# Where the memory attention's value products of a head stand in TensorE's order, and which bank they fill

## The chip, the cores and the metric

The kernel runs on one core of a Trainium2 chip. The metric is the device time of one execution in microseconds (us), the median of several runs.

## The reference, cut to what matters

One layer with four branches over 2048 positions of width 1024. All branches start from one wide projection `x @ w_in`; each is multiplied by a SiLU of its own gate columns, projected back to width 1024, gated and added; an output projection and a layer norm end the layer. The change touches only the fourth branch, attention over a memory of 256 rows with four heads of 128:

```python
def memory_cross_attention(q, mem, w_mem_kv):
    kv = mem @ w_mem_kv
    k = kv[..., :XA_WIDTH].reshape(b, m, XA_HEADS, XA_HEAD_DIM)
    v = kv[..., XA_WIDTH:].reshape(b, m, XA_HEADS, XA_HEAD_DIM)
    qh = q.reshape(b, s, XA_HEADS, XA_HEAD_DIM)
    scores = jnp.einsum('bshd,bmhd->bhsm', qh, k) / math.sqrt(XA_HEAD_DIM)
    p = jax.nn.softmax(scores, axis=-1)
    out = jnp.einsum('bhsm,bmhd->bshd', p, v)
    return out.reshape(b, s, XA_WIDTH)
...
y_xa = memory_cross_attention(q_xa, mem, w_mem_kv) * jax.nn.silu(g_xa)
```

## The kernel before

The sequence is worked off in two halves of 1024 positions; a half has two chunks, c = 0 and 1, of 512. Every fp32 product is made of three passes over operands split into a high and a low part (`pass3`).

The projection `x @ w_in` is made in 36 *pairs* of weight tiles for each half. A pair is fourteen *pieces*, numbered 0 to 13, of six products of 512 columns each, 84 in all, into the banks J0 to J2. It is a scheme with seven products for eight, so that sums of weights must be made first: GpSimd (POOL) makes the sums SR and the low parts WLS, ScalarE (ACT) the high parts WHS, WH1, WH2, and VectorE (DVE) the low parts WL1 and WL2. ACT copies a bank out (`shared`), DVE adds the other banks to it (`summed`, four of a pair, after pieces 5, 9, 11 and 13). Each engine runs its own written-out list: for every pair its share of each piece, and behind (on TensorE: ahead of) a piece whatever stands under that number in a dictionary of *hooks*. An engine works through its list in order, and a wait holds all that stands behind it.

The memory attention of a half runs over four pairs XA0+0 to XA0+3, one for each head, and the first pair of the following merge, M3. The queries of head h come out of pair XA0+h. What is done for a head h, with its lines:

- ACT and DVE split the queries into XQH (line 1555) and XQL (line 2120), behind DVE's second `summed` of the pair.
- TensorE makes `memory_scores(h)` (line 1033) behind pair XA0+h: 24 products of 256 columns, chunk 0 into the banks Z0 and Z1, chunk 1 into ACC and OB.
- in the next pair DVE takes the maxima (`memory_max`, line 2101), ACT the exponentials (line 1564), DVE normalises the rows and turns them by 32x32 squares (`memory_norm`, lines 2109 to 2115); SP moves the squares through HBM and back (`move_blocks`, lines 636 and 642); ACT and DVE split the result into PTH (line 1575) and PTL (line 2130, `memory_turned`).
- TensorE makes `memory_values(h)` (line 1046), 6 products of 512 columns for each chunk, both into the bank OB (`BR[1][0]` is ACC, `BR[1][1]` is OB; chunk c goes to `BR[1][c]`), and DVE multiplies them by the gate (`memory_output`, line 2140).

TensorE's order before is pair XA0+h, then the values of head h-1, then the scores of head h:

```python
for h in range(HEADS):
    pair(g0 + XA0 + h)
    if h:
        memory_values(half, h - 1)
    memory_scores(half, h)
merge(half, 3, {13: lambda: memory_values(half, HEADS - 1)})
```

The values of chunk 0 and the scores of chunk 1 share ACC and OB, so that the scores of chunk 1 wait until DVE has read the values of the head before (`wait_if(pe, y_f, ...)`, line 1038). On DVE the hooks of these pairs are, behind the pieces named: 1 maxima, 3 norm, 5 SiLU, 9 `memory_turned`, 10 `memory_queries` (XQL), 13 `memory_output`.

Of the kernel before, what the change touches and what calls it, by code (L numbers as in the profile page):

```python
# [18 lines left out]
NC = T // C  # L19
KD = D // P  # L20
HEADS = 4
# [20 lines left out]
SQUARE = 32  # L42
GROUPS = P // SQUARE
# [46 lines left out]
def wait_if(engine, semaphore, count):  # L90
    if count > 0:
        engine.wait_ge(semaphore, count)
# [83 lines left out]
def build(nc, xt, xrow, memt, w8, w4, wgate, wpool, prm, cst, ln_g, ln_b, out):  # L176
    with ExitStack() as ctx:
# [132 lines left out]
        BR = [[Z0, Z1], [ACC, OB]]  # L310
# [58 lines left out]
        def y_count(half, n, h=KB):  # L369

            return half * NB * KB * NC + (n * KB + h) * NC
# [43 lines left out]
        def by_tile(keys):  # L415

            return keys.rearrange("p (b g r) -> p b g r", g=GROUPS, b=MEM // P)

        def as_moved(c):

            return PR[c][:].rearrange("p t m -> p (t m)").rearrange("p (n b q) -> p n b q", b=MEM // P, q=SQUARE)
# [31 lines left out]
        def _(sp):  # L453
# [158 lines left out]
            def load_memory_keys(half, h):  # L612

                if h:
                    sp.wait_ge(sc_done, 4 * (half * HEADS + h))
                else:
                    sp.wait_ge(gates_done, 2 * HEADS * (half + 1))
                for i in range(2):
                    sp.dma_start(KM[i][:].bitcast(F32), km_keep[i, :, h * MEM:(h + 1) * MEM]).then_inc(km_back, 16)
# [24 lines left out]
            def merge(half, n):  # L644
                g0 = half * PAIRS + (M0, M1, M2, M3)[n]

                def first_sums():
                    if n == 2:
                        sp.wait_ge(y_f, y_count(half, 2))
                    elif n == 3:  # L650
                        sp.wait_ge(xo_done, NC * HEADS * (half + 1))
                    if n:
                        load_merged(half, n, 0)
                        load_merged(half, n, 1)

                if n:
                    def first_weights():
                        if n == 1:
                            sp.wait_ge(mix_done, HEADS * (half + 1))
                        elif n == 2:  # L660
                            sp.wait_ge(xc_f, HEADS * (half + 1))
                        else:
                            sp.wait_ge(sc_done, 4 * HEADS * (half + 1))
                        load_b(half, n, 0)
                    hooks = {8: first_weights}
                    if n == 3:
                        hooks[3] = lambda: move_blocks(half, HEADS - 1)
                    if n == 2:
                        hooks[5] = lambda: order_gates(half, HEADS - 1)
                    pair(g0, hooks)  # L670
                pair(g0 + 1, {7: first_sums, 9: lambda: load_b(half, n, 1)}, 0 if n else BESIDE)
                pair(g0 + 2, {4: lambda: exchange(half, n, 0), 9: lambda: load_b(half, n, 2)})
                if n == 2:
                    load_memory_keys(half, 0)
                if n < NB - 1:
                    pair(g0 + 3, {4: lambda: exchange(half, n, 2), 9: lambda: load_b(half, n, 3)})
                    exchange(half, n, 4)
                    exchange(half, n, 6)
                    return

                def load_out(ks, made):

                    for k in ks:
                        sp.wait_ge(pr_done, PRODUCTS * (g0 + 3) + made)
                        sp.dma_start(OR[k][:], w8[WO0 + k]).then_inc(big_raw[k], 16)

                def merged_back():
                    for f in range(KEPT):
                        wait_kept(sp, half, NB - 1, f)
                        sp.dma_start(MERGED[:, f, :], pk_m[f]).then_inc(m_back, 16)  # L690

                sp.wait_ge(s_raw, 4 * (g0 + 4))
                sp.wait_ge(a_lo, g0 + 4)
                sp.wait_ge(t_lo, g0 + 3)
                load_out((0,), 0)

                def second_slot():
                    sp.wait_ge(t_lo, g0 + 4)
                    load_out((1,), 0)

                pair(g0 + 3, {2: second_slot, 3: lambda: load_b(half, n, 3), 4: lambda: exchange(half, n, 2),
                              5: lambda: load_out((2, 3), 3), 7: lambda: load_out((4, 5), 4),
                              11: lambda: load_out((6, 7), 6), 12: merged_back})
                load_merged(half, n, 6)
                load_merged(half, n, 7)
# [44 lines left out]
            for half in range(HALVES):  # L750
# [15 lines left out]
                for n, first in enumerate((POOL0, LRU0, XA0)):  # L766
                    for h in range(HEADS):
                        hooks = {}
                        if n == 1:
                            hooks = {5: lambda: (load_gate_weights(half, h), h and order_gates(half, h - 1))}  # L770
                        if n == 2 and not h:
                            hooks = {5: lambda: load_memory_values(half, h)}
                        elif n == 2:
                            hooks = {0: lambda: load_memory_keys(half, h), 3: lambda: move_blocks(half, h - 1),
                                     13: lambda: load_memory_values(half, h)}
                        pair(g0 + first + h, hooks)
                    merge(half, n + 1)

# [34 lines left out]
        def _(pe):  # L813
# [215 lines left out]
            def memory_scores(half, h):  # L1029
                hh = half * HEADS + h  # L1030
                pe.wait_ge(km_back, 32 * (hh + 1))
                pe.wait_ge(xq_lo, hh + 1)
                if h == 0:
                    pe.wait_ge(mu_done, f_count(half, 2))
                wait_if(pe, ex_done, 4 * NC * hh)
                for c in range(NC):
                    if c:
                        wait_if(pe, y_f, y_count(half, 3, h))
                    for t in range(C // P):
                        q = slice(c * C + t * P, c * C + (t + 1) * P)  # L1040
                        to = BR[c][t // 2][:, (t % 2) * MEM:(t % 2 + 1) * MEM]
                        mm = pass3(to, (XQH[:, q], XQL[:, q]), (KM[0][:], KM[1][:]), True)
                        if t % 2:
                            mm.then_inc(sc_done, 1)

            def memory_values(half, h):
                hh = half * HEADS + h
                pe.wait_ge(vm_back, 32 * (hh + 1))
                for c in range(NC):
                    pe.wait_ge(pt_done, NC * hh + c + 1)  # L1050
                    for m in range(MEM // P):
                        mm = pass3(BR[1][c][:], (VM[0][:, m, :], VM[1][:, m, :]), (PTH[c][:, m, :], PTL[c][:, m, :]), m == 0)
                    mm.then_inc(xo_done, 1)

            for half in range(HALVES):
# [14 lines left out]
                    pair(g0 + LRU0 + h, {5: lambda: gates(half, h - 1)} if h else {})  # L1070
                merge(half, 2, {5: lambda: gates(half, HEADS - 1)})

                for h in range(HEADS):
                    pair(g0 + XA0 + h)
                    if h:
                        memory_values(half, h - 1)
                    memory_scores(half, h)
                merge(half, 3, {13: lambda: memory_values(half, HEADS - 1)})


                def part_of(t, part, ks):
# [599 lines left out]
        def _(dve):  # L1681
# [448 lines left out]
                    V_.tensor_tensor(as_product(PTL[c]), as_moved(c), as_product(PTH[c]).bitcast(F32), ALU.subtract  # L2130
                                     ).then_inc(pt_done, 1)

            def memory_output(half, h):
                hh = half * HEADS + h
                for c in range(NC):
                    dve.wait_ge(xo_done, NC * hh + c + 1)
                    dve.wait_ge(sil, (half * NB + 3) * KB + h + 1)
                    y = Y[h][:, c * C:(c + 1) * C].rearrange("p (t i q) -> p i t q", i=GROUPS, q=SQUARE)
                    made = BR[1][c].rearrange("p (i t q) -> p i t q", i=GROUPS, q=SQUARE)
                    V_.tensor_tensor(y, made, y, ALU.mult).then_inc(y_f, 1)  # L2140


# [38 lines left out]
            for half in range(HALVES):  # L2181
# [57 lines left out]

                def hooks_of(h):  # L2240

                    return {1: lambda: memory_max(half, h), 3: lambda: memory_norm(half, h),
                            5: lambda: silu(half, 3, h, AG[h % 2][:]), 9: lambda: memory_turned(half, h),
                            13: lambda: memory_output(half, h)}

                for h in range(HEADS):
                    hooks = hooks_of(h - 1) if h else {}
                    hooks[10] = lambda: memory_queries(half, h)
                    pair(g0 + XA0 + h, hooks)
                merge(half, 3, hooks_of(HEADS - 1))  # L2250

                rest_rows(half, 0, slice(6, 8), 2)
                rest_rows(half, 1, slice(0, 8), 3)
# [288 lines left out]
```

## Time and profile before

| | us |
|---|---|
| median of 3 runs | 2305.55 |
| lowest and highest | 2305.26, 2305.99 |
| the profiled execution's own time | 2303.36 |
| its span | 2301.6 |
| TensorE busy in the span | 2283.5 |
| VectorE, GpSimd, ScalarE busy | 1441.2, 1224.2, 1060.4 |

TensorE's clock was granted at full speed throughout. The profile's page gives shares of busy time and the chain of work that ended last. A timeline row is: start in us from the span's start, duration in us, engine, line, operation, output <- inputs, shape, count of instructions merged into the row, and in square brackets the idle time of the engine just before with what ended it. TensorE's products overlap: one is shown with some 0.39 us, but the next may start 0.227 us after it, so that pace and waits are read from starts.

### The profile page before, as it was taken

The page shows a single profiled execution, that of the slowest core. Times are in us where ns is not written, and L with a number is a line of the kernel's source. Part 1 is how long each engine was busy: PE and PEld are TensorE (multiplying, and loading weights), DVE is VectorE, ACT ScalarE, POOL GpSimd, SP SyncE. Part 2 cuts the span into 40 slices and gives each one's busy share as a digit, 9 for nine tenths or more (in the row PEclk, how much of TensorE's full clock was granted, in tenths as well). Part 3 has the DMA queues.
Part 4 walks back from the last instruction along what each step waited for, and adds up shares of the span by engine and source line. Part 5 has one row for each costly group of instructions (what it writes and reads, how often), then busy time and mean ns, then how long its engine had stood idle before and what let it go on. Part 6 is the DMA issues. An engine that isn't in the chain of part 4 may idle for free.

```text
span 2301.6 us, 29983 instructions
## 1 busy us (share of the span) xinstructions
PE 2283.5 (99%) x10824; PEld 1887.2 (82%) x10824; DVE 1441.2 (63%) x1658; ACT 1060.4 (46%) x1627; POOL 1224.2 (53%) x847
## 2 busy tenths in 40 slices
PE   9999999999999999999999999999999999999998
PEld 6888888888878888888888888888888778878887
DVE  7555552763486477468877777723844595486476
ACT  5555542342484255332576676632342683355220
POOL 1666653864456355435476566644763556345341
PEclk9999999999999999999999999999999999999999
DMA  6544422124343344373344544322133334354442
GB/s 234 188 158 156 145 75 96 55 83 133 108 112 124 133 126 141 109 278 143 107 159 139 166 154 130 118 95 75 55 123 135 85 99 146 128 144 126 145 166 83
DMA packets 114419, 297.84 MB, mean 129 GB/s; under 512 B 11232, under 2 KB 41056, under 8 KB 113248
## 3 DMA queue, kind: packets, MB, share of 16 engines
q1 hardware_dynamic: 112544, 290.68, 38.1%
q10 hardware_dynamic: 1728, 5.24, 0.7%
q8 instruction: 87, 1.43, 0.3%
q14 instruction: 60, 0.49, 0.1%
HBM read 216.19 MB, written 71.30 MB: 125 GB/s over the span
## 4 chain that ended last, share of the span: by engine, by line
PE 96%; issue 2%; DVE 2%; DMA 1%; ACT 0%; DVEq 0%; ACTq 0%
PE J L817 20%; PE J L819 20%; PE J L818 20%; PE AO L989 8%; PE ZZ L989 8%; PE AO L817 2%; PE AO L819 2%; PE AO L818 2%; PE ZZ L819 2%; PE ZZ L818 2%; PE ZZ L817 2%; PE AO L943 1%; PE JX L943 1%; PE ZZ L1024 1%; PE ZZ L912 1%
## 5 line engine op out<-in xcount | busy, mean ns | idle before, releaser
L2326 POOL TENSOR_TENSOR WLS<-SR,WHS 128x512 fp32r<-128x512 f32 x264 | 411.5, 1577 | 109.4 <-ACT WHS L1151 101.6
L817 PE MATMUL J<-XBH,WHS 128*128 128x512 f32 x1152 | 452.3, 393 | 0.0
L819 PE MATMUL J<-XBH,WLS 128*128 128x512 f32 x1152 | 449.1, 390 | 0.0
L818 PE MATMUL J<-XBL,WHS 128*128 128x512 f32 x1152 | 448.8, 390 | 0.0
L817 PE MATMUL J<-XBH,WH 128*128 128x512 f32 x864 | 340.0, 394 | 0.2
L819 PE MATMUL J<-XBH,WL 128*128 128x512 f32 x864 | 337.0, 390 | 0.0
L818 PE MATMUL J<-XBL,WH 128*128 128x512 f32 x864 | 336.7, 390 | 0.0
L2318 POOL TENSOR_TENSOR SR<-RAW 128x512 f32<-128x512 f32 x71 | 106.4, 1498 | 293.0 <-DMA RAW<-w 254.5
L819 PEld LDWEIGHTS J<-XBH,WLS 128*128 128x128 f32 x1152 | 216.3, 188 | 46.0
L817 PEld LDWEIGHTS J<-XBH,WHS 128*128 128x128 f32 x1152 | 216.4, 188 | 43.6 <-DVE XBL L1703 0.2
L818 PEld LDWEIGHTS J<-XBL,WHS 128*128 128x128 f32 x1152 | 216.4, 188 | 43.5 <-issue 0.2
L1736 DVE TENSOR_TENSOR ST<-J,ST 128x512 f32<-128x512 f32 x160 | 109.4, 685 | 210.9 <-PE J L819 169.4
L2375 POOL TENSOR_TENSOR REST<-REST,SHARE 128x512 f32<-128x512 f32 (+3 forms) x160 | 165.6, 1038 | 119.2 <-DVE REST L1891 116.7
L2392 POOL TENSOR_TENSOR BL<-BRAW,BH 128x512 fp32r<-128x512 f32 x64 | 89.3, 1400 | 220.2 <-ACT BH L1419 220.0
L817 PEld LDWEIGHTS J<-XBH,WH 128*128 128x128 f32 x864 | 162.3, 188 | 39.3 <-issue 7.3
L1151 ACT CAST WHS<-SR 128x1024 fp32r<-128x1024 f32 x144 | 151.3, 1051 | 92.3 <-POOL SR L2318 91.0
L819 PEld LDWEIGHTS J<-XBH,WL 128*128 128x128 f32 x864 | 162.2, 188 | 34.7
L818 PEld LDWEIGHTS J<-XBL,WH 128*128 128x128 f32 x864 | 162.3, 188 | 31.7 <-issue 0.2
L2318 POOL TENSOR_TENSOR SR<-SR,RAW 128x512 f32<-128x512 f32 x71 | 104.5, 1471 | 110.1 <-PE J L819 107.3
L1233 ACT COPY ST<-J 128x512 f32<-128x512 f32 x160 | 93.9, 589 | 126.0 <-PE J L819 125.0
L1891 DVE TENSOR_TENSOR_SCAN REST<-KEEP,REST,ZZ 128x513 f32<-128x513 f32 x96 | 122.7, 1278 | 25.7 <-ACT SHARE L1361 24.6
L2318 POOL TENSOR_TENSOR SR<-RAW,SR 128x512 f32<-128x512 f32 x71 | 100.7, 1418 | 49.0 <-PE J L819 48.2
(298 smaller groups left out, 4751.2 us busy)
## 6 DMA issues: line engine op xcount, KB each, us to landing
RAW<-w SPq DMA_DIRECT2D x144, 512.0 KB, 3.7
pk_m<-MB SPq DMA_DIRECT2D x56, 512.0 KB, 5.1
MB<-pk_m SPq DMA_DIRECT2D x48, 512.0 KB, 4.1
KC<-pk_k SPq DMA_DIRECT2D x40, 512.0 KB, 5.3
VC<-pk_v SPq DMA_DIRECT2D x40, 512.0 KB, 4.4
BRAW<-w SPq DMA_DIRECT2D x64, 256.0 KB, 5.1
XRAW<-xt SPq DMA_DIRECT2D x8, 1024.0 KB, 13.2
pk_v<-STL SPq DMA_DIRECT2D x16, 512.0 KB, 5.0
```

The costliest lines, as they stand in the source:

```text
L817: nc.tensor.matmul(to, wh, xh, start=first, stop=True, skip_group_check=True)
L818: nc.tensor.matmul(to, wh, xl, start=False, stop=True, skip_group_check=True)
L819: return nc.tensor.matmul(to, wl, xh, start=False, stop=True, skip_group_check=True)
L989: mm = nc.tensor.matmul(BR[p][c][:], w[p][:, k, :], y[k][:, c * C:(c + 1) * C], start=(k == 0 and m == 0), stop=(k == KB - 1 and m == 2))
L1151: nc.scalar.copy(WHS[:, k, :], SR[:, k, :]).then_inc(w_hi, 1)
L1233: nc.scalar.copy(dest(g)[p][:, c * C:(c + 1) * C], J[(g + bank) % 2][:]).then_inc(cp_done, 1)
L1736: V_.tensor_tensor(d, bank[:], d, ALU.add).then_inc(ad_done, 1)
L1891: V_.tensor_tensor_scan(REST[:, j, 0:n + 1], KEEP[:, gs % 2, 0:n + 1], ZB[gs % 2][:, 0:1].broadcast_to([P, n + 1]), 1.0 if diag else REST[ ...
L2318: G_.tensor_tensor(SR[:, 4 * j:4 * j + 4], a, b, op).then_inc(s_raw, 1)
L2326: low = G_.tensor_tensor(WLS[:, k, :], SR[:, k, :], WHS[:, k, :].bitcast(F32), ALU.subtract)
L2375: G_.tensor_tensor(w, w, SHARE[gs % 2][:, 0:n], ALU.mult).then_inc(w_done, 1)
L2392: G_.tensor_tensor(BL[f % 2][:], BRAW[f % 2][:], BH[f % 2][:].bitcast(F32), ALU.subtract).then_inc(b_lo, 1)
```

## The change

A head's values are no longer made behind the next pair. Those of heads 0 to 2 are made inside the pair after that, chunk 0 ahead of piece 1 and chunk 1 ahead of piece 5, into the bank JX, which nothing else uses in this stage; the scores follow their own pair directly. The last head's values stay ahead of piece 13 of the pair M3, chunk 0 into JX and chunk 1 into ACC. On TensorE the wait ahead of the scores' second chunk is gone, and the values wait until DVE has read what was in their bank. On DVE `memory_output` goes, chunk by chunk, behind pieces 2 and 4 of the pair that makes the values, and XQL is made ahead of `memory_turned`, both behind piece 10. On SP the load of a head's values VM goes from piece 13 of its own pair to piece 6 of the next, behind the moves of the squares.

```diff
+        def values_bank(h, c):
+            return ACC if c and h + 1 == HEADS else JX
@@ SP
                     if n == 3:
                         hooks[3] = lambda: move_blocks(half, HEADS - 1)
+                        hooks[6] = lambda: load_memory_values(half, HEADS - 1)
...
-                            hooks = {0: lambda: load_memory_keys(half, h), 3: lambda: move_blocks(half, h - 1),
-                                     13: lambda: load_memory_values(half, h)}
+                            hooks = {0: lambda: load_memory_keys(half, h), 3: lambda: move_blocks(half, h - 1)}
+                            if h > 1:
+                                hooks[6] = lambda: load_memory_values(half, h - 1)
@@ TensorE, memory_scores
                 for c in range(NC):
-                    if c:
-                        wait_if(pe, y_f, y_count(half, 3, h))
@@ TensorE, memory_values
-            def memory_values(half, h):
+            def memory_values(half, h, chunks):
                 pe.wait_ge(vm_back, 32 * (hh + 1))
-                for c in range(NC):
+                for c in chunks:
                     pe.wait_ge(pt_done, NC * hh + c + 1)
+                    if h or c:
+                        pe.wait_ge(y_f, y_count(half, 3, h) + (c if h + 1 < HEADS else 0))
                     for m in range(MEM // P):
-                        mm = pass3(BR[1][c][:], ...)
+                        mm = pass3(values_bank(h, c)[:], ...)
@@ TensorE, the stage
+                def earlier_values(h):
+                    return {1: lambda: memory_values(half, h, (0,)), 5: lambda: memory_values(half, h, (1,))}
                 for h in range(HEADS):
-                    pair(g0 + XA0 + h)
-                    if h:
-                        memory_values(half, h - 1)
+                    pair(g0 + XA0 + h, earlier_values(h - 2) if h > 1 else {})
                     memory_scores(half, h)
-                merge(half, 3, {13: lambda: memory_values(half, HEADS - 1)})
+                hooks = earlier_values(HEADS - 2)
+                hooks[13] = lambda: memory_values(half, HEADS - 1, range(NC))
+                merge(half, 3, hooks)
@@ VectorE, memory_output
-                    made = BR[1][c].rearrange(...)
+                    made = values_bank(h, c)[:].rearrange(...)
@@ VectorE, the stage
-                    return {1: lambda: memory_max(half, h), 3: lambda: memory_norm(half, h),
-                            5: lambda: silu(half, 3, h, AG[h % 2][:]), 9: lambda: memory_turned(half, h),
-                            13: lambda: memory_output(half, h)}
+                    hooks = {1: lambda: memory_max(half, h), 3: lambda: memory_norm(half, h),
+                             5: lambda: silu(half, 3, h, AG[h % 2][:]), 10: lambda: memory_turned(half, h)}
+                    if h:
+                        hooks[2] = lambda: memory_output(half, h - 1, (0,))
+                        hooks[4] = lambda: memory_output(half, h - 1, (1,))
+                    return hooks
                 for h in range(HEADS):
                     hooks = hooks_of(h - 1) if h else {}
-                    hooks[10] = lambda: memory_queries(half, h)
+                    hooks[10] = lambda: (memory_queries(half, h), h and memory_turned(half, h - 1))
                     pair(g0 + XA0 + h, hooks)
-                merge(half, 3, hooks_of(HEADS - 1))
+                hooks = hooks_of(HEADS - 1)
+                hooks[13] = lambda: memory_output(half, HEADS - 1, range(NC))
+                merge(half, 3, hooks)
```

## Rows read from the trace of the kernel before

**Rows 1.** The page, chain that ended last: share of the span by engine.

```profile
PE 96%; issue 2%; DVE 2%; DMA 1%; ACT 0%; DVEq 0%; ACTq 0%
```

**Rows 2.** Waits of TensorE: engine, line, waited for, us in total, times, longest.

```profile
PE AO L817 <- DVE Y L2140: 2.9, 6, 0.7
PE AO L817 <- DVE PTL L2130: 2.6, 5, 0.5
```

**Rows 3.** TensorE's timeline, first half: pair XA0+0, its scores, starts of three pairs.

```profile
793.05 0.39 PE L817 MATMUL J<-XBH,WH 128*128 128x512 f32 x1
...
812.10 0.28 PE L817 MATMUL ZZ<-KM,XQH 128*128 128x256 f32 x1
...
814.97 0.40 PE L817 MATMUL J<-XBH,WH 128*128 128x512 f32 x1
...
841.24 0.40 PE L817 MATMUL J<-XBH,WH 128*128 128x512 f32 x1
...
867.58 0.40 PE L817 MATMUL J<-XBH,WH 128*128 128x512 f32 x1
...
893.92 0.40 PE L817 MATMUL J<-XBH,WH 128*128 128x512 f32 x1
```

**Rows 4.** TensorE's timeline, the last head's values in M3: first product.

```profile
911.62 0.39 PE L817 MATMUL AO<-PTH,VM 128*128 128x512 f32 x1
```

**Rows 5.** TensorE's timeline behind pair XA0+2: the two waits there.

```profile
862.51 0.50 PE L817 MATMUL AO<-PTH,VM 128*128 128x512 f32 x1 [0.51 <-DVE PTL L2130]
...
866.04 0.39 PE L817 MATMUL AO<-KM,XQH 128*128 128x256 f32 x1 [0.45 <-DVE Y L2140]
```

**Rows 6.** VectorE's timeline, pair XA0+2 and into the next.

```profile
851.72 1.22 DVE L1803 SCALAR_TENSOR_TENSOR Y<-Y,AG 128x1024 f32<-128x1024 f32 x1 [1.30 <-ACT Y L1289]
852.87 2.31 DVE L1754 TENSOR_TENSOR WL<-RAW,WH 128x1024 fp32r<-128x1024 f32 x1
855.10 0.68 DVE L1736 TENSOR_TENSOR XQR<-J,XQR 128x512 f32<-128x512 f32 x1
857.91 4.54 DVE L2130 TENSOR_TENSOR PTL<-PR,PTH 128x1024 fp32r<-128x1024 f32 x2 [2.14 <-ACT PTH L1575]
862.39 1.21 DVE L2120 SCALAR_TENSOR_TENSOR XQL<-XQR,XQH 128x1024 fp32r<-128x1024 f32 x1
...
864.72 1.27 DVE L2140 TENSOR_TENSOR Y<-AO,Y 128x512 f32<-128x512 f32 x2
...
866.52 1.27 DVE L2101 TENSOR_REDUCE SM<-ZZ 128x2 f32<-128x512 f32 x2
...
869.84 0.18 DVE L2109 RECIPROCAL SM<-SM 128x4 f32<-128x4 f32 x1 [0.86 <-ACT PR L1564]
870.06 1.14 DVE L2111 TENSOR_SCALAR PR<-PR,SM 128x256 f32<-128x256 f32 x4
...
872.57 2.21 DVE L2111 TENSOR_SCALAR PR<-PR,SM 128x256 f32<-128x256 f32 x4
874.82 1.25 DVE L2115 STREAM_TRANSPOSE PB<-PR 128x1024 f32<-128x1024 f32 x1
```

**Rows 7.** ScalarE's timeline, same pair: the queries' high part.

```profile
855.81 1.06 ACT L1555 ACTIVATE XQH<-XQR 128x1024 fp32r<-128x1024 f32 x1 [0.63 <-DVE XQR L1736]
```

**Rows 8.** Line 2130 over the span: shortest, median, longest ns.

```profile
L2130 DVE TENSOR_TENSOR PTL<-PR,PTH x16: 1225/2305/2316, 831.6 to 2100.6; 128x1024 fp32r<-128x1024 f32 x16
```

**Rows 9.** Busy time in one period: us, PE, PEld, DVE, ACT, POOL; clock, DMA share, GB/s.

```profile
841.24:867.58 26.34, 25.38 (x122) 20.79 (x121) 21.89 (x29) 13.68 (x28) 12.61 (x8) 1.00 0.48 141
```

**Rows 10.** VectorE's timeline in M3: last turn and last low part of head 3.

```profile
901.15 1.25 DVE L2115 STREAM_TRANSPOSE PBL<-PR 128x1024 f32<-128x1024 f32 x1
...
911.38 1.26 DVE L2130 TENSOR_TENSOR PTL<-PR,PTH 128x1024 fp32r<-128x1024 f32 x1 [0.97 <-ACT PTH L1575]
```

**Rows 11.** SP's queue, same pair: the moves back of the squares, the load of VM.

```profile
850.24 4.31 SPq L642 DMA_DIRECT2D PR<-pk_t  x8
...
864.20 0.81 SPq L628 DMA_DIRECT2D VM<-vm_keep  x2
```

More of the change, by code:

```diff
@@ L1044, in memory_scores @@
                             mm.then_inc(sc_done, 1)
-            def memory_values(half, h):
+            def memory_values(half, h, chunks):
                 hh = half * HEADS + h
                 pe.wait_ge(vm_back, 32 * (hh + 1))
-                for c in range(NC):
+                for c in chunks:
                     pe.wait_ge(pt_done, NC * hh + c + 1)
+                    if h or c:
+                        pe.wait_ge(y_f, y_count(half, 3, h) + (c if h + 1 < HEADS else 0))
                     for m in range(MEM // P):
-                        mm = pass3(BR[1][c][:], (VM[0][:, m, :], VM[1][:, m, :]), (PTH[c][:, m, :], PTL[c][:, m, :]), m == 0)
+                        mm = pass3(values_bank(h, c)[:], (VM[0][:, m, :], VM[1][:, m, :]), (PTH[c][:, m, :], PTL[c][:, m, :]), m == 0)
                     mm.then_inc(xo_done, 1)
@@ L2131, in memory_turned, with memory_output @@
                                      ).then_inc(pt_done, 1)
-            def memory_output(half, h):
+            def memory_output(half, h, chunks):
                 hh = half * HEADS + h
-                for c in range(NC):
+                for c in chunks:
                     dve.wait_ge(xo_done, NC * hh + c + 1)
@@ L2138, in memory_output @@
                     y = Y[h][:, c * C:(c + 1) * C].rearrange("p (t i q) -> p i t q", i=GROUPS, q=SQUARE)
-                    made = BR[1][c].rearrange("p (i t q) -> p i t q", i=GROUPS, q=SQUARE)
+                    made = values_bank(h, c)[:].rearrange("p (i t q) -> p i t q", i=GROUPS, q=SQUARE)
                     V_.tensor_tensor(y, made, y, ALU.mult).then_inc(y_f, 1)
```

## The prediction

> **What bounds the kernel now.** I read the page's chain first: 96% of the span is TensorE [rows 1], so that only a change to TensorE's work, pace or waits can move the time. The change leaves its products as they are, number and shape; what it can win are waits. The view of TensorE's waits names two kinds at one place of the kernel [rows 2]: six waits for DVE's product Y of line 2140, 2.9 us, and five for PTL of line 2130, 2.6 us. Both lie behind pairs XA0+1 to XA0+3 of either half, as the timeline shows for one of them [rows 5]: the second chunk of the values waits for PTL, and two chunks later the scores' second chunk waits until DVE has emptied the bank.
>
> The view understates them, since products overlap: a product is drawn 0.39 us long while the next may start 0.227 us after it. So I price the waits from starts. Pair XA0+0 runs from 793.05 to 812.10, 19.05 us for 84 products, or 0.2268 each, and its 24 score products from there to 814.97, 2.87 us, both free of waits [rows 3]. A head's values are 12 products, 12 x 0.2268 = 2.72. A period of pair, values and scores is thus 19.05 + 2.72 + 2.87 = 24.64 us of work. The three periods of the first half, from start to start, take 26.27, 26.34 and 26.34 [rows 3]: 78.95 for 73.92, 5.03 too much. The second half repeats it with three periods of 26.33 on average. Together 2 x 5.03 = about 10.1 us, 0.44% of the kernel, is what the change can win at most.
>
> **Why the waits are there.** VectorE's order behind the pair's second sum (855.10) is PTL twice, XQL, two sums, Y twice, then the maxima [rows 6]. DVE waits 2.14 us for ScalarE's PTH before PTL, and PTL ends at 862.45; the bank's readers (864.72 on) come later still. TensorE ends its pair at 841.24 + 19.05 = 860.29 and needs all of this at once.
>
> **The change part by part.** I take a period with values in it, its pair starting at S, and give each engine's times from S. TensorE: piece 0 to 1.36, first values to 2.72, pieces 1 to 4 to 8.16, second values to 9.52, pieces 5 to 13 to 21.77, scores to 24.64.
>
> *XQL ahead of the scores.* It is now due at 21.77 at once, without values in between. Piece 9 ends at 16.32; DVE's sum started 0.26 behind it before (855.10 against 841.24 + 13.60) and takes 0.68 [rows 6], so 17.3; XQH starts 0.03 later and takes 1.06 [rows 7], 18.4; XQL takes 1.21 [rows 6], or 2.3 if it meets GpSimd as most PTL did (shortest 1225, median 2305 ns) [rows 8]: it ends at 19.6 to 20.7, 1.1 to 2.2 early. DVE now idles 1.1 us there for XQH; before it idled 2.14 for PTH.
>
> *PTL* (two, 2.45 to 4.6 us) follows and ends between 22.1 and 25.3, the first by 23.0. Due dates: first values of the next pair, S + 24.64 + 1.36 = 26.0, and second values, 32.8. That wait (2.6 us by the view) goes, and nothing takes its place.
>
> *Two sums* behind it were ahead of no wait before; they now end by 26.6. The earlier is due at the next pair's piece 2, 24.64 + 4.08 = 28.7: cover of 2.1 us or more.
>
> *Maxima, output, norm.* WL2 (0.6) follows the sums, and the maxima start at 0.4 to 2.6 behind the next pair's start; from their start to the norm's end it took 866.52 to 876.07, 9.55 us [rows 6], so that the norm ends at 9.9 to 12.2, some 11 in the middle. `memory_output` of chunk 0 (half of the 1.27 of two) falls into DVE's wait for the exponentials, 0.86 us [rows 6], so it costs the norm nothing or 0.1; it waits for the values, done at 2.72 + 0.28, which is earlier. Behind it on DVE are norm, output of chunk 1, four sums, SiLU. The bank JX is free by 5.6, due 8.16. The output of chunk 1 waits for TensorE until 9.8 at most, so it is hidden behind the norm. The first sum then ends by 13.3 and is due at piece 12, 19.04. The SiLU waits for ScalarE's tanh anyway (1.30 idle before it [rows 6]).
>
> *The wait on the bank.* The values are held for DVE's read of JX in place of the scores. Behind that wait stand ten pieces; but its due dates above leave 2.5 us.
>
> *SP.* VM's load, two issues of 0.81 us, leaves the place behind piece 12 and stands behind the eight moves of the squares (4.31 us) [rows 11], ahead of piece 12's weight load; it waits for values made by 9.52, when SP is still at the moves. SP then waits for nothing but the weight buffers, as before; VM is due a pair later. Only in M3 does it delay the branch weights, by 0.8 us; ScalarE splits these behind PTH, so zero.
>
> *M3.* The values of heads 2 and 3 are both in this pair. Before, from the end of DVE's last turn (902.40) to the start of the last PTL (911.38) it took 8.98 us, mostly the move through HBM [rows 10], and the values began at 911.62, without a wait [rows 4]. After: the norm's end at 9.9 to 12.2, plus 8.98, plus 1.25 to 2.3, is 20.1 to 23.5; the second chunk is due at 20.40 + 1.36 = 21.76. The wait is 0 to 1.7 us per half; from the middle, with the last PTL alone as here (1.26 [rows 10]), it is 11 + 8.98 + 1.26 = 21.2 and no wait; I take 0.25.
>
> *Changing over.* Two more changes of operand and bank per pair. No row shows JX in this place; J0 to J2 change every two pieces inside a clean 19.05 [rows 3]. Bounds zero and 0.05 for each of 14, 0.7; a gain is excluded, since a product can't start before its turn. I take 0.3.
>
> **The sum.** 10.1 - 2 x 0.25 - 0.3 = 9.3 us. Against the profiled execution's 2303.36 that is 2294.1; that execution lies 2.19 under the median of the runs, and so the prediction is 2305.55 - 9.3 = **2296.3 us**. The view of TensorE's waits lists, beside these two kinds [rows 2], only one at the start of the span and a few tenths, none of them between M3 and the end, so that the gain should pass to the end.
>
> **The rivals.** The thin place is DVE: 21.89 us busy in a period of 26.34 [rows 9]. In the new order it can't avoid 1.1 us for XQH and 0.2 for the exponentials, so that its round is 21.89 + 1.3 = 23.2 of 24.64. GpSimd is busy 12.61 us of it, and operations that met it went from 1.23 to 2.31 (PTL [rows 8]) or from 1.14 to 2.21 (four row scalings [rows 6]). The Trainium skill's page "SBUF — State Buffer", section "Who interferes with whom", says that a DVE instruction with two SBUF inputs contends with a GpSimd instruction that reads SBUF, and that whichever starts first blocks the other for its whole length. By that rule XQL, moved to where GpSimd subtracts, would be one of the long ones, which alone moves no end; the trace agrees, with PTL at 2305 against 1225.
>
> 1. *DVE is late by some.* Two more operations of a round meet GpSimd (XQL and the first four scalings): 23.2 + 2.2 = 25.4, 0.75 over. Three rounds less the 1.1 of margin at XQL leave 1.15, and M3 waits 1.7 + 0.75: 3.6 per half, 7.2 in all, and a gain of 2.9: 2302.7. Against it: these are places where before only some met it. 0.14.
> 2. *DVE becomes the bound (slower).* XQL, all scalings and the SiLU meet it: 23.2 + 3.3 = 26.5, 1.86 over the new period. Three rounds, 5.6 - 1.1 = 4.5, and M3 at 1.7 + 1.9 = 3.6: 8.1 per half, 16.2 against 10.1: 2305.55 + 6.1 = 2311.7. It is slower than before once a round passes 25.7 or so. Against it: GpSimd is idle half of the time. 0.07.
> 3. *M3 takes some back.* PTL of head 3 is late by its full 1.7 in both halves: 10.1 - 3.4 - 0.3 = 6.4: 2299.2. For it: the last turn is late by what the maxima are late. 0.11.
>
> **How the numbers follow.** The forecast has 0.68; its own range, with 0 to 0.7 for changing over and none to half of M3's wait, is 2295.5 to 2297.9. Upwards the range takes in rival 3 and the half of rival 1 that is nearer to the forecast, to 2301.5, so that some 0.14 is left out above; downwards, 10.1 without any loss and 0.7 for the slower first products behind a change of operands give 2294.7. What a measurement of this kernel can tell from no change is about 0.2%, 4.6 us, 2300.9. Faster than that: forecast and rival 3, 0.79. Same: rival 1, 0.14. Slower: rival 2, 0.07.
>
> **What would show it.** Right: no waits for PTL or Y on TensorE; three periods of 24.6 to 24.8 per half; XQL ending a microsecond or more before the pair; DVE idle for XQH some 1.1 us and for hardly anything else. Wrong: gaps ahead of the scores (XQL late: rival 1 or 2) with DVE's rounds over 24.64; a gap ahead of M3's last values (rival 3); gaps ahead of the values inside the pairs, which would mean that the bank comes free late; or a new wait behind M3, which would mean that something there was only just in time.

## The result, and the profile after

The changed kernel took 2293.92 us in the median (2293.61 to 2294.62) where the kernel before took 2305.41 (2305.02 to 2305.99): a ratio of 0.995, 95% interval 0.9933 to 0.9968, 11.5 us less. The forecast was 2296.3 with a range from 2294.7 to 2301.5: the direction was right, and the waits that it named went, but the measured time lies 0.8 us under the range. The profiled execution of after took 2293.96 us, 9.40 less than that of before (2303.36). These two differences, 11.5 and 9.4, are what the experiments had to explain.

The page's chain of after, shares of the span by engine, against [rows 1]:

```profile
PE 97%; DVE 1%; DMA 1%; issue 0%; DVEq 0%
```

The view of TensorE's waits in after (engine, line, waited for, us in total, times, longest), against [rows 2]:

```profile
PE AO L908 <- DMA MW<-w: 4.4, 1, 4.4
PE AO L823 <- DMA VC<-pk_v: 0.8, 3, 0.3
PE J L823 <- DVE WL L1764: 0.2, 1, 0.2
```

Both kinds of wait are gone, and none has come into the memory attention: what is listed lies at the start of the span and in the first branch of either half. TensorE's timeline in after, first half, the starts of the three pairs XA0+1 to XA0+3, of M3 and of the pair behind it, with the two chunks of head 1's values inside pair XA0+3; answers to [rows 3, 4]:

```profile
815.00 0.40 PE L823 MATMUL J<-XBH,WH 128*128 128x512 f32 x1
...
836.94 0.40 PE L823 MATMUL J<-XBH,WH 128*128 128x512 f32 x1
...
861.60 0.40 PE L823 MATMUL J<-XBH,WH 128*128 128x512 f32 x1
...
862.98 0.39 PE L823 MATMUL JX<-PTH,VM 128*128 128x512 f32 x1
...
869.78 0.39 PE L823 MATMUL JX<-PTH,VM 128*128 128x512 f32 x1
...
886.26 0.40 PE L823 MATMUL J<-XBH,WH 128*128 128x512 f32 x1
...
908.04 0.39 PE L823 MATMUL AO<-PTH,VM 128*128 128x512 f32 x1
...
910.76 0.39 PE L823 MATMUL J<-XBH,WH 128*128 128x512 f32 x1
```

A period with values is 24.66 us (836.94 to 861.60, and 861.60 to 886.26), where the forecast had 24.64 of work. From 815.00 to 910.76 it is 95.76, and the same stretch of before, from 814.97 to the start of the pair behind M3 at 915.70, is 100.73: 4.97 less. The second half gives 5.02. So in the two profiled executions this stage gives 9.99 us, of the 10.1 that the forecast held to be there. Their whole times differ by less, 9.40, mostly because the stretch from the pair behind M3 to the second half's pair XA0+0 took 1067.26 us in after and 1066.69 in before. Further executions of before took 1066.82 to 1067.83 for it, so this is scatter, and that 9.40 lies so near to the 9.3 of the forecast is chance.

VectorE's timeline in after, from the second sum of pair XA0+3 into M3, against [rows 6, 10]:

```profile
878.17 0.68 DVE L1746 TENSOR_TENSOR XQR<-J,XQR 128x512 f32<-128x512 f32 x1
879.98 2.08 DVE L2130 SCALAR_TENSOR_TENSOR XQL<-XQR,XQH 128x1024 fp32r<-128x1024 f32 x1 [1.13 <-ACT XQH L1565]
881.98 4.54 DVE L2140 TENSOR_TENSOR PTL<-PR,PTH 128x1024 fp32r<-128x1024 f32 x2
886.44 1.28 DVE L1746 TENSOR_TENSOR AG<-J,AG 128x512 f32<-128x512 f32 x2
...
888.37 1.28 DVE L2111 TENSOR_REDUCE SM<-ZZ 128x2 f32<-128x512 f32 x2
...
890.76 0.68 DVE L2150 TENSOR_TENSOR Y<-JX,Y 128x512 f32<-128x512 f32 x1
891.70 0.18 DVE L2119 RECIPROCAL SM<-SM 128x4 f32<-128x4 f32 x1 [0.27 <-ACT PR L1574]
...
894.43 1.18 DVE L2121 TENSOR_SCALAR PR<-PR,SM 128x256 f32<-128x256 f32 x4
895.65 1.25 DVE L2125 STREAM_TRANSPOSE PBL<-PR 128x1024 f32<-128x1024 f32 x1
896.82 0.65 DVE L2150 TENSOR_TENSOR Y<-JX,Y 128x512 f32<-128x512 f32 x1
...
903.97 1.31 DVE L2140 TENSOR_TENSOR PTL<-PR,PTH 128x1024 fp32r<-128x1024 f32 x1 [0.45 <-ACT PTH L1585]
905.75 1.77 DVE L2140 TENSOR_TENSOR PTL<-PR,PTH 128x1024 fp32r<-128x1024 f32 x1 [0.46 <-ACT PTH L1585]
```

XQL ends at 882.06, and the scores begin at 883.38: 1.3 us to spare. The output of chunk 0 (890.76) lies in the wait for the exponentials, of which 0.27 is left where it was 0.86. The last PTL ends at 907.52, and its values are due at 908.04: half a microsecond to spare.

### The profile page after: what moved, and what is told of

Its sections match the earlier page's. It is cut to its first block, busy times and chain, and to the rows that moved or that the text cites. A ratio compares the mean times of both kernels' runs of the same rounds, so it can differ in the third digit from the quotient of the medians.

```text
span 2292.2 us, 29991 instructions
## 1 busy us (share of the span) xinstructions
PE 2279.5 (99%) x10824; PEld 1886.8 (82%) x10824; DVE 1444.4 (63%) x1658; ACT 1060.2 (46%) x1627; POOL 1224.3 (53%) x847
## 4 chain that ended last, share of the span: by engine, by line
PE 97%; DVE 1%; DMA 1%; issue 0%; DVEq 0%
PE J L823 21%; PE J L825 21%; PE J L824 21%; PE ZZ L995 8%; PE AO L995 8%; PE ZZ L825 2%; PE ZZ L824 2%; PE ZZ L823 2%; PE AO L825 2%; PE AO L824 2%; PE AO L823 2%; PE AO L949 1%; PE JX L949 1%; PE ZZ L1030 1%; PE JX L825 1%; PE JX L823 1%
## 5 line engine op out<-in xcount | busy, mean ns | idle before, releaser
L2333 POOL TENSOR_TENSOR SR<-RAW 128x512 f32<-128x512 f32 x71 | 100.6, 1417 | 269.8 <-DMA RAW<-w 230.8
```

Source lines behind the costliest of these rows:

```text
L2333: G_.tensor_tensor(SR[:, 4 * j:4 * j + 4], a, b, op).then_inc(s_raw, 1)
```

## The experiments

### Both kernels again

No edit. The theory was that the profiled execution of before had been a short one by chance.

> The kernel before, unchanged. The sum of the prediction was made against a profiled execution of 2303.36 us, 2.19 under the median of the runs; with that execution as the start, 9.3 us less is 2294.1, and 2293.9 was measured. Theory A: that one execution was short by chance, in what lies outside the memory attention (the start with its loads, the attention part), so that another profiled execution of the same kernel comes out at 2305 to 2306, with the memory attention's three periods at 26.3 us each in either half and about 2 us more elsewhere. Theory B: the profiled execution of this kernel is always some 2 us shorter than the others: again 2303.4, and a median of 2305.4.

> The changed kernel, unchanged. Both theories of the offset have the three periods at 24.66 us. Theory A: its executions scatter as those of before do, by a microsecond or two, and the difference of the medians over many runs is nearer to the 10.0 us that the periods give than to the 11.5 first measured. Theory B, that something outside the memory attention also became shorter by 1.5 us: the difference stays at 11.5.

Before took 2306.36 in the median of eleven runs as `before_again`, and 2305.90 in 21 runs beside it, from 2304.15 to 2307.50; its profiled execution took 2306.36. After took 2294.09 (2293.95 to 2295.20). So the first profiled execution of before, 2303.36, was a short one, as theory A had it; but theory A looked for the rest outside the memory attention and would have the difference shrink to 10.0, and both fell: the difference is 11.8. A place where the two executions of before differ is seen on TensorE's timeline of `before_again`, in M3 of the first half:

```profile
895.11 0.40 PE L817 MATMUL J<-XBH,WH 128*128 128x512 f32 x1
...
915.21 0.50 PE L817 MATMUL AO<-PTH,VM 128*128 128x512 f32 x1 [0.88 <-DVE PTL L2130]
...
918.07 0.39 PE L817 MATMUL J<-XBH,WH 128*128 128x512 f32 x1
```

M3 is 22.96 us long here, 918.07 - 895.11, where it was 915.70 - 893.92 = 21.78 in the first execution: TensorE waits for the last head's last PTL. VectorE and GpSimd at this place in `before_again`, where GpSimd's row is the second of two subtractions:

```profile
912.82 2.34 DVE L2130 TENSOR_TENSOR PTL<-PR,PTH 128x1024 fp32r<-128x1024 f32 x1 [1.16 <-ACT PTH L1575]
```

```profile
912.78 1.30 POOL L2326 TENSOR_TENSOR WLS<-SR,WHS 128x512 fp32r<-128x512 f32 x1
```

And the same subtraction in the first execution of before, where that PTL started at 911.38 and took 1.26 us [rows 10]:

```profile
911.52 2.28 POOL L2326 TENSOR_TENSOR WLS<-SR,WHS 128x512 fp32r<-128x512 f32 x1
```

In the first execution VectorE was first by 0.14 us: PTL was short, and GpSimd's subtraction took 2.28. In `before_again` GpSimd was first by 0.04 us: its subtraction took 1.30, PTL took 2.34, and TensorE paid. The Trainium skill's page "SBUF — State Buffer", section "Who interferes with whom", says that the ports that the two engines share are an exclusive lock and that the order of issue decides who blocks; the two traces agree, with 1.26 against 2.34 us for the same PTL. That the block lasts for the whole instruction, which the prediction has from there, the page says only of the 2-port modes; here the traces show it too, since PTL ended at 915.16, 1.08 us behind the subtraction's end, and takes 1.22 us and more by itself. Beside this, the start of the span up to pair XA0+0 was 1.1 us longer in `before_again`, 794.16 against 793.05, and the stretch between the two halves' stages 0.6 us.

### XQL behind PTL again

On the changed kernel:

```diff
-                    hooks[10] = lambda: (memory_queries(half, h), h and memory_turned(half, h - 1))
+                    hooks[10] = lambda: (h and memory_turned(half, h - 1), memory_queries(half, h))
```

> The changed kernel, with XQL behind the two PTL again, as before; the values stay inside the pairs and in JX. Theory: the order on VectorE carries the gain as much as the place of the values. PTL then starts at once behind PTH (880.9 in the trace of after) and takes two times 2.3, so that XQL ends at 886.7 to 887.6 where the scores are due at 883.4: a wait of 3.3 to 4.2 us ahead of the scores of heads 1 to 3, 20 to 25 us in all: 2314 to 2319, slower than before. Rival: the place and the bank of the values carry it, and the order is for neatness: 2294 to 2296.

2323.38 us (2321.20 to 2324.72), a ratio of 1.0073 (1.0057 to 1.0088): 29 us over after, and slower than before. Its waits of TensorE, one row, and VectorE in pair XA0+3:

```profile
PE ZZ L823 <- issue: 19.2, 6, 3.2
```

```profile
889.31 4.54 DVE L2140 TENSOR_TENSOR PTL<-PR,PTH 128x1024 fp32r<-128x1024 f32 x2 [2.13 <-ACT PTH L1585]
893.78 1.21 DVE L2130 SCALAR_TENSOR_TENSOR XQL<-XQR,XQH 128x1024 fp32r<-128x1024 f32 x1
```

Six waits of 3.2 us ahead of the scores, 3.4 by the starts, where the theory had 3.3 to 4.2; the view doesn't name XQL, but XQL's end at 894.99 and the scores' start at 895.09 do. The rival, that place and bank carry the gain alone, falls. The time is 4 to 9 us over what was expected, because products ran slowly behind five of these waits; that is told below.

### VectorE's order alone

On the kernel before:

```diff
-                            5: lambda: silu(...), 9: lambda: memory_turned(half, h),
+                            5: lambda: silu(...), 10: lambda: memory_turned(half, h),
...
-                    hooks[10] = lambda: memory_queries(half, h)
+                    hooks[10] = lambda: (memory_queries(half, h), h and memory_turned(half, h - 1))
```

> The kernel before, with VectorE's new order of XQL and PTL alone; the values stay behind the pair and in ACC and OB. Theory: the wait moves from the scores to the values. XQL ends 1.3 us ahead of the pair's end, PTL of chunk 0 1.0 behind it and that of chunk 1 2.2 to 3.3 behind it, so that the values wait 1.0 and 0 to 0.9 and the scores' second chunk 0 to 0.4: 1.0 to 2.3 per head where it was 1.7: 2301 to 2309, no change that can be told, and no gain near 10. Rival: the order alone wins most: under 2298.

2305.63 us (2305.16 to 2306.84), ratio 0.9999 (0.9990 to 1.0008): no change, as the theory had it. Two rows of its waits:

```profile
PE AO L817 <- DVE PTL L2130: 8.4, 12, 0.9
...
PE J L817 <- DVE WL L1754: 0.2, 1, 0.2
```

The wait for Y has gone, and the waits for PTL have become twelve with 8.4 us, from 2.6 [rows 2]: the order moves the wait, the place takes it away. That the time stays the same hides two terms: the three periods of the two halves take 1.7 us more than in the first execution of before (26.60 to 26.62 us each), while M3 has no wait in either half, its last PTL ending 18.55 and 18.54 us behind M3's start; the latter comes up again below. So the order without the new place wins nothing, place and bank without the order (`xql_last`) lose, and XQL's place in the new arrangement is worth 29 us. JX alone, with the values at their old place, was not tried.

### The output of chunk 0 behind the norm

On the changed kernel:

```diff
-                        hooks[2] = lambda: memory_output(half, h - 1, (0,))
-                        hooks[4] = lambda: memory_output(half, h - 1, (1,))
+                        hooks[4] = lambda: (memory_output(half, h - 1, (0,)), memory_output(half, h - 1, (1,)))
```

> The changed kernel; only VectorE's memory_output of chunk 0 goes from behind the maxima to behind the norm, next to that of chunk 1. Theory: JX is then emptied at 11.2 us behind a pair's start while the second values are due at 8.2, and the wait on the bank, which cost nothing in after, shows: 1.5 to 3.1 us in each of six pairs: 2303 to 2313. Rival: the order of the outputs doesn't matter: 2294.

2321.44 us (2319.55 to 2324.28), ratio 1.0074 (1.0059 to 1.0089). One row of its waits, and TensorE's timeline at the first of them:

```profile
PE JX L823 <- DVE Y L2150: 18.1, 6, 3.0
```

```profile
844.89 0.39 PE L825 MATMUL J<-XBH,WL 128*128 128x512 f32 x1
848.29 0.77 PE L823 MATMUL JX<-PTH,VM 128*128 128x512 f32 x1 [3.01 <-DVE Y L2150]
848.86 0.63 PE L824 MATMUL JX<-PTL,VM 128*128 128x512 f32 x1
849.28 0.63 PE L825 MATMUL JX<-PTH,VM 128*128 128x512 f32 x1
```

The wait on the single bank is there, six times 3.0 us, at the upper end of the 1.5 to 3.1 expected. So the early output behind piece 2 is what makes the wait on JX free. Again the time is over the range, by 8 us, for the slow products: 848.86 to 849.28 is 0.42 us for a product that takes 0.227.

### No bank of its own

In the kernel before, chunk 0 of a head's values fills ACC and chunk 1 fills OB (not both OB, as the list of a head's work has it). On the changed kernel:

```diff
-            return ACC if c and h + 1 == HEADS else JX
+            return BR[1][c]
...
+                    if c and h > 1:
+                        pe.wait_ge(y_f, y_count(half, 3, h - 1))
...
-                    if h or c:
-                        pe.wait_ge(y_f, y_count(half, 3, h) + (c if h + 1 < HEADS else 0))
+                    if h + 1 < HEADS:
+                        pe.wait_ge(ex_done, 4 * NC * (hh + 2))
```

> The changed kernel with the values in ACC and OB, as before, in place of JX; they then wait for the exponentials of the scores that lie there, and the scores' second chunk waits until the values before are read. Theory: without a bank of their own the values at piece 1 wait for ScalarE, which ends the exponentials 7.1 us behind the pair's start while the values are due at 1.4: 4 to 5.8 us in each of six pairs: 2318 to 2329, slower than before. Rival: the place alone carries the gain: under 2298.

2342.59 us (2341.81 to 2343.33), ratio 1.0162 (1.0148 to 1.0176). One row of its waits:

```profile
PE AO L823 <- ACT PR L1576: 34.9, 6, 5.8
```

5.8 us in each of six pairs, the upper end of what was expected (24 to 35 in all), and some 12 more in slow products. Without the bank JX the place inside the pair would have cost more than the wait that it removes.

### The last values earlier in M3

On the changed kernel:

```diff
-                hooks[13] = lambda: memory_values(half, HEADS - 1, range(NC))
+                hooks[11] = lambda: memory_values(half, HEADS - 1, range(NC))
```

> The changed kernel; only the last head's values stand ahead of M3's piece 11 and not of piece 13, 2.72 us earlier. In the trace of after the low parts of that head end 19.0 and 21.3 us behind the start of M3, and the values are due at 20.4 and 21.8. Theory: the margin there is half a microsecond, so that with due dates of 17.7 and 19.0 TensorE waits 1.3 for the first and 0.9 for the second chunk in either half: 2298.5. Rival: the last head's chain follows TensorE's place (it is released by TensorE's pieces), and no wait comes: 2294.

2298.47 us (2298.19 to 2299.41), ratio 0.9972 (0.9961 to 0.9984): the 2298.5 of the theory. Two rows of its waits:

```profile
PE JX L823 <- DMA VM<-vm_keep: 2.6, 2, 1.3
PE AO L823 <- DVE PTL L2140: 1.0, 2, 0.5
```

The size was right, one cause was not foreseen: the first chunk's 1.3 us is put down to the load of VM, which stands behind the eight moves on SP; its last issue is at 902.1, it takes 3.2 us to land, and the products start at 905.35. The first PTL ended at 905.22, so it would have held them nearly as long. The margin in M3 is thus held by two chains, and both margins are shorter than 2.72 us.

### The last values later, in the kernel before

On the kernel before, behind M3's piece 13 (`before_m3_late`), and ahead of piece 2 of the next pair (`before_m3_later`):

```diff
-                    pair(g0, inside)
+                    pair(g0, {} if n == 3 else inside)
+                if n == 3:
+                    inside[13]()
```

```diff
-                    pair(g0, inside)
+                    pair(g0, {} if n == 3 else inside)
                 for i in range(1, 4):
-                    pair(g0 + i, {}, ...)
+                    pair(g0 + i, {2: inside[13]} if n == 3 and i == 1 else {}, ...)
```

> The kernel before; only the last head's values stand behind M3's piece 13 and not ahead of it, 1.36 us later. Two profiled executions of the kernel before differ at this one place: in one the last PTL went alone and took 1.26 us, and the values began without a wait; in the other GpSimd's subtraction had begun first, PTL took 2.34, and TensorE waited 1.03 us. Theory: that place is a matter of chance in the kernel before, worth 0 or some 1.1 us in either half, and the change also took it away, by making the values 2.7 us later in their pair; then 1.36 us more slack takes it away here as well: no wait for PTL in M3, a median 0.5 to 1.6 us under that of the kernel before (2304.3 to 2305.4) and no executions above 2306.5. Rival: the scatter of the kernel before lies elsewhere (the first loads): median and scatter as before, 2305.9 and up to 2307.5.

2304.93 us (2303.74 to 2306.78) beside 2304.89 of before (2303.25 to 2307.40), ratio 0.9999 (0.9990 to 1.0007). The expectation failed: the median didn't fall, and the runs still spread over 3.0 us, beside 4.2 in before. The profiled execution showed why that doesn't decide it; VectorE in M3 of the first half, which starts at 894.40 here:

```profile
913.22 2.23 DVE L2132 TENSOR_TENSOR PTL<-PR,PTH 128x1024 fp32r<-128x1024 f32 x1 [2.52 <-ACT PTH L1577]
```

This PTL, the last, ended at 915.45, 21.05 us behind M3's start, because the way through HBM, from VectorE's last turn to ScalarE's PTH, took 9.26 us this time where it took 7.77 to 8.14 in the first two executions of before. The second chunk was due at 19.04 + 1.36 = 20.40, and TensorE still waited 0.7 us. So 1.36 us more room were too few in this execution, and the edit had not made M3 free of waits.

> The kernel before; only the last head's values go further back, ahead of piece 2 of the pair behind M3, 4.1 us later than in before. With 1.36 us more room the median had not fallen, but its profiled execution showed why that proves little: the move through HBM took 9.26 us there instead of 7.8, the last PTL then met GpSimd, and even so late a place waited 0.8 us. Theory: the last PTL of the kernel before ends anywhere between 18.6 and 22 us behind M3's start, by chance of a transfer's landing and of who of VectorE and GpSimd starts first; with 23 us of room nothing waits: the first and the second half's stage have no waits for PTL behind M3, and the median is 0.6 to 2.0 us under that of the kernel before of this call. Rival: the median is the same, and the 1 to 2 us by which the kernel before lies over its first profiled execution are not in M3.

2304.10 us in eleven runs, from 2303.77 to 2304.58, beside 2305.79 of before, from 2303.56 to 2307.31 in fifteen: 1.69 less, and the scatter falls from 3.75 to 0.81 us. The paired ratio, 0.9994 (0.9985 to 1.0003), doesn't exclude no change by itself; but 14 of the 15 runs of before are slower than the slowest of these eleven, and the trace has no wait in M3. Two rows of its waits, the same 5.5 us behind the pairs as [rows 2] and nothing for M3:

```profile
PE AO L817 <- DVE Y L2140: 2.9, 6, 0.7
PE AO L817 <- DVE PTL L2130: 2.6, 5, 0.5
```

Its last PTL ended 21.20 and 19.98 us behind M3's start in the two halves; at the old place, where the second chunk was due at 19.04, TensorE would have waited for both.

### Three more looks at the kernel before

> The kernel before once more, to see in its trace the two M3 pairs. Theory: from M3's start to that of the next pair 21.79 us or 1 to 2 us more, by the end of the last PTL (under or over 19.05 behind M3's start); the execution's time follows that sum and the start of the span. Rival: 21.8 in both halves, and the time differs elsewhere.

> As before_look2, a further execution. Theory: each M3 pair 21.8 or 23 to 24 us, by chance. Rival: 21.8 always.

> As before_look2, a further execution. Theory: each M3 pair 21.8 or 23 to 24 us, by chance. Rival: 21.8 always.

With these there are five profiled executions of the kernel before. From the starts of M3 and of the next pair, and the ends of the last PTL from M3's start, in us, first half / second half:

| execution | time | length of M3 | last PTL ends |
|---|---|---|---|
| first | 2303.36 | 21.79 / 21.79 | 18.73 / 18.65 |
| `before_again` | 2306.36 | 22.97 / 21.79 | 20.05 / 18.84 |
| `before_look2` | 2305.81 | 22.81 / 22.87 | 19.86 / 19.96 |
| `before_look3` | 2305.84 | 21.81 / 22.95 | 18.81 / 20.01 |
| `before_look4` | 2304.73 | 22.86 / 21.79 | 19.96 / 18.82 |

M3 waited in five of ten halves, by 1.0 to 1.2 us, always where the last PTL ended past 19.04. The mean is 1.1 us an execution, and the first execution is the only one with none. In all ten halves it goes by who is first: in the five short ones the last PTL starts 0.03 to 0.19 us ahead of GpSimd's second subtraction and takes 1.22 to 1.31; in the five long ones that subtraction is already under way, and PTL takes 1.72 to 2.34. Beside M3 and the start of the span, which the theory named, the stretch between the halves scatters too, from 1066.69 to 1067.83 us, so that the times don't follow M3 and the start alone. One row of the waits of `before_look2`, two more than the five of [rows 2]:

```profile
PE AO L817 <- DVE PTL L2130: 3.8, 7, 0.7
```

## Why the prediction was right or wrong

**The waits at the scores and values: right.** They were 10.1 us and went to the last tenth; the periods with values in them are 24.66 where 24.64 was worked out. Only two in each half are such, though, and not three as the prediction's signs have it: the first period, from 815.00 to 836.94, has no values any more and takes 21.94 us, and the values of head 2 stand in M3 beside those of head 3. The parts were tried one by one: the order alone changes nothing, and the new place without the order, without the early output, or without JX is slower than before. The bank alone was not tried.

**XQL, PTL, outputs, norm: right.** XQL ended 1.3 us early (1.1 to 2.2 expected), VectorE idled 1.13 for XQH (1.1), the norm ended at 896.90, 10.6 behind the pair's start (9.9 to 12.2). VectorE's round had room: rivals 1 and 2 didn't come. Their condition was met in part: XQL ran into GpSimd and took 2.08 us, but the scalings, of which the second set of a period had taken 2.21 in before [rows 6], went alone, each set at 1.14 to 1.20 us.

**M3, as a loss: wrong by 0.5.** 0.25 per half was allowed for a wait that didn't come; the margin was 0.52. For any wait PTL would have had to end 0.5 later, for rival 3's full 1.7 us 2.2 later.

**Changing over: wrong by 0.3.** The values inside the pairs cost next to nothing: from the pair's start at 861.60 over six products of piece 0 to the first values at 862.98 it is 1.38, and 30 products later the second values start at 869.78, 6.80, which is 0.2267 for each product. The 0.05 us that the forecast set for each change of operand came from no row; these rows give 0.02 for the first and nothing for the second. The lower end of the range counts 0.7 us of gain for slower first products, though the forecast had ruled out a gain here; no run shows one. Of the 0.8 us allowed for M3 and for changing over together, 0.1 was lost.

**What the change can win at most: the step that failed.** The forecast took 10.1 us as the most that could be won, from one execution, and put the kernel before's wait in M3 at nothing, since the last values began there without one [rows 4, 10]. They were free by 0.3 us: PTL ended 18.73 behind the pair's start, and was due at 19.04. In five of the eight halves of the further executions it came too late. The change moves these values 2.7 us back in their pair, by the other values that now lie ahead of them, and VectorE's last turn by only 2.2 (from 8.48 to 10.64 behind the pair's start); and the scatter of the end is gone too: in the six halves of after's two executions and of `after_m3_early` the last PTL ends at 21.25 to 21.27, although its start scatters from 19.49 to 19.96. So the change took away a wait that the first execution of before didn't show: 1.1 us in the mean, up to 2.1. 9.99 + 1.1 = 11.1, of 11.5 to 11.8 measured; with these 1.1 us in its ceiling the forecast's range would have begun at 2293.6 and held the measured 2293.92. The other part of the miss is the 0.7 us of allowances above that were not needed.

What keeps after's end so steady was not tried by an edit, but the traces show what it follows. GpSimd's first subtraction in M3 of after, first half:

```profile
904.33 2.10 POOL L2341 TENSOR_TENSOR WLS<-SR,WHS 128x512 fp32r<-128x512 f32 x1
```

It ends at 906.43, and the last PTL, which started at 905.75 while it was under way, ends at 907.52. In all six halves this subtraction ends 20.17 to 20.19 us behind M3's start, and the last PTL 1.1 us after it, whenever it had started.

**The offset: a sign that was passed over.** The prediction noted that the profiled execution lay 2.19 us under the median, which is below even the quickest of the runs, and carried the difference through as if it were a constant of the profile. It wasn't one: after's profiled execution lies at its median (2293.96 to 2293.92). The five profiled executions of before have a mean of 2305.22, 1.86 over the first: 1.1 of it is M3, 0.4 the stretch between the halves, 0.3 the start. Had the offset been read as waits that other executions have, the place with a margin of 0.3 us was there in the rows to be named.

What stays open is small. The mean of the five profiled executions of before less that of the two of after is 11.26 us, and 11.16 of it lies between the start of pair XA0+1 and that of the pair behind M3, in the two halves together. The stretch up to pair XA0+0 took 793.05 to 794.16 us in the five and 793.08 and 793.42 in the two, the stretch between the halves 1066.69 to 1067.83 and 1067.26 and 1066.89; their means differ by 0.1 us together. The medians of the runs differ by 0.2 to 0.6 us more than these profiled executions; no trace shows where.

## What to carry to other kernels

A profile is one execution: where its time lies off the median of the runs, look for a place whose due date is met by a few tenths, since other executions will miss it, and count a change that widens that margin as a gain. When work that reads a late result is moved, move the order of the engine that makes it along with it, and give it a bank that nobody else holds: here the order alone won nothing, and the place lost time without the order and without the bank. And price every wait that an arrangement makes possible against a due date in microseconds; here XQL's margin of 1.3 us, less the 4.54 of the two PTL put ahead of it and the 1.0 by which they start later than XQL did, plus the 0.87 by which XQL was shorter there (1.21 for 2.08), gives a wait of 3.4 us, which the starts show.

## What the runs showed of the hardware that was not expected

Of the 18 waits of TensorE of 3 us and more that `output_late`, `xql_last` and `no_jx` made in the memory attention, 15 cost more than themselves. Busy time and granted clock in stretches of `output_late` (columns: stretch, us, then busy time of PE, PEld, DVE, ACT and POOL, granted clock, DMA share, GB/s), ahead of, in, behind and well behind the wait at 844.89, and behind the third wait, from 903.97 to 907.37:

```profile
836.00:845.00 9.00, 9.00 (x46) 7.51 (x44) 8.07 (x15) 5.65 (x19) 4.04 (x4) 1.00 0.45 146
845.00:848.20 3.20, 0.28 (x2) 0.00 (x0) 3.08 (x8) 0.12 (x1) 0.35 (x1) 1.00 0.40 164
848.20:852.00 3.80, 3.71 (x10) 2.99 (x11) 0.69 (x1) 0.00 (x0) 0.00 (x0) 0.55 0.93 282
852.00:856.00 4.00, 4.00 (x19) 3.30 (x18) 1.73 (x2) 2.39 (x3) 0.29 (x1) 1.00 0.83 191
...
907.30:911.00 3.70, 3.63 (x16) 3.05 (x17) 1.30 (x2) 0.55 (x1) 0.00 (x0) 1.00 0.96 274
```

Behind the first wait the clock was granted at 0.55, that is mostly at 1.2 GHz, and products started 0.43 us apart; then it was back at 2.4. So it was behind four of the six waits; behind the third and the fifth, just as long, it stayed at 1.00, and the products kept their pace of 0.23. From pair XA0+1 to the pair behind M3 `output_late` takes 26.1 us more than after in the two halves, and its waits, by the starts, make 19.0 of it (18.1 by the view); so some 7 us, 1.8 for each of the four, went into the slower clock. In `xql_last` it is 30.3 against 20.2, in five of six places, and in `no_jx` 48.4 against 35.9, in all six, behind waits of 5.8 us. The waits of the kernel before, up to 1.2 us by the starts, and of `after_m3_early`, up to 1.5, had nothing of the kind. What tells the two waits of `output_late` apart that were not followed by it was not found.
